# Loads, the roots' product and the narrowing in another order in a recurrent block, and one gate product made earlier

**Trace summary.** One profiled execution on the slowest core, in us unless ns is written; L12 is line 12 of the kernel. 1 busy time (PEld: TensorE's weight loads), 2 busy tenths in 40 slices (PEclk: granted clock), 3 DMA queues, 4 the chain that ended last, 5 costly groups with the idle time before them and its releaser, 6 DMA issues.

```text
span 1993.1 us, 30053 instructions; the slowest of 8 cores (1985.4 to 1993.2 us)
## 1 busy us (share of the span) xinstructions
PE 1876.8 (94%) x11524; PEld 1137.9 (57%) x11598; DVE 1056.3 (53%) x1175; ACT 754.8 (38%) x832; POOL 109.1 (5%) x178
## 2 busy tenths in 40 slices
PE   0899898998979999999999999999999999999996
PEld 0455454554546666666666656566565655656564
DVE  5769686787762111111465463555635556454557
ACT  5488686767872011011223323132231322313244
POOL 0000000000000000000000000000000000000025
PEclk9899899999989999999999999999999999999998
DMA  9957745117335543335664426344253442534304
GB/s 272 266 154 163 159 123 106 35 32 123 67 64 107 92 77 72 64 67 87 144 122 84 81 47 106 67 82 78 50 107 66 83 73 55 106 65 85 70 17 169
DMA packets 40172, 193.62 MB, mean 97 GB/s; under 512 B 3936, under 2 KB 16480, under 8 KB 20832
## 3 DMA queue, kind: packets, MB, share of 16 engines
q0 software_dynamic: 18432, 132.65, 37.7%
q1 hardware_dynamic: 21600, 59.05, 9.2%
HBM read 315.94 MB, written 8.39 MB: 163 GB/s over the span
## 4 chain that ended last, share of the span: by engine, by line
PE 87%; DMA 4%; DVE 3%; issue 2%; ACT 2%; SPq 1%; POOL 0%; DVEq 0%; ACTq 0%; POOLq 0%
PE ps L661 30%; PE ps L412 17%; PE ps L681 12%; PE ps L496 8%; PE ps L457 8%; PE ps L614 6%; PE ps L709 2%; DMA xT<-xpT 1%; PE ps L503 1%; DMA xm<-xmT 1%; DMA xf<-xpT 1%; DMA xt<-xw 1%; PE ps L521 1%; DVE sb_c L1045 1%; DVE xc L1103 1%
## 5 line engine op out<-in xcount | busy, mean ns | idle before, releaser
L661 PE MATMUL ps<-h2T,slab 128*128 128x342 bf16 x4128 | 600.6, 307 | 0.0
L661 PEld LDWEIGHTS ps<-h2T,slab 128*128 128x128 bf16 x4128 | 399.9, 97 | 200.5 <-issue 2.9
L681 PE MATMUL ps<-gated,slab 128*128 128x512 bf16 x1125 | 247.2, 379 | 1.4
L457 PE MATMUL ps<-hT,slab 128*128 128x342 bf16 (+1 forms) x1456 | 230.3, 314 | 12.5 <-ACT sb_c L799 7.9
L412 PE MATMUL ps<-hT,slab 128*128 128x342 bf16 x1536 | 230.5, 308 | 0.0
L1355 DVE TENSOR_TENSOR xr<-ps,xr 128x1024 f32<-128x1024 f32 x144 | 172.2, 1220 | 97.8 <-PE ps L681 97.8
L1323 DVE SCALAR_TENSOR_TENSOR acv<-upv,par_s,acv 128x1024 f32<-128x1024 f32 x88 | 112.8, 1282 | 194.7 <-ACT acv L988 194.6
L457 PEld LDWEIGHTS ps<-hT,slab 128*128 128x128 bf16 x1456 | 143.7, 99 | 98.8 <-issue 19.0
L412 PEld LDWEIGHTS ps<-hT,slab 128*128 128x128 bf16 x1536 | 149.5, 97 | 75.8
L681 PEld LDWEIGHTS ps<-gated,slab 128*128 128x128 bf16 x1152 | 112.7, 98 | 134.7
L496 PE MATMUL ps<-xT,wlx 128*128 128x512 bf16 x751 | 172.0, 386 | 12.8 <-DMA xT<-xpT 11.9
(11 more groups left out here) (137 smaller groups left out, 1813.5 us busy)
## 6 DMA issues: line engine op xcount, KB each, us to landing
slab<-w_up POOLq DMA_DIRECT2D x44, 1024.0 KB, 8.3
slab<-w_inp POOLq DMA_DIRECT2D x36, 1024.0 KB, 9.9
slab<-w_dn POOLq DMA_DIRECT2D x22, 1024.0 KB, 10.8
xt<-xw SPq DMA_DIRECT2D x16, 1024.0 KB, 6.0
xm<-xmT SPq DMA_DIRECT2D x16, 514.0 KB, 15.0
xs<-xmT SPq DMA_DIRECT2D x48, 171.0 KB, 4.4
xf<-xpT SPq DMA_DIRECT2D x16, 512.0 KB, 19.5
wst<-w_lx SPq DMA_DIRECT2D x8, 1024.0 KB, 15.9
```

The lines of the kernel that those rows point to most:

```text
L457: last = pe.matmul(ps[:, bk, 0:c1 - c0], lhsT=wv[:, k, w0:w0 + 128], rhs=hT[:, k, c0:c1], start=(k == 0), stop=(k == KC - 1))
L661: last = pe.matmul(ps[:, 3 * wi + g, 0:GW], lhsT=wv[:, k, wi * 128:wi * 128 + 128], rhs=h2T[:, g, k, :], start=(k == 0), stop=(k == KC - 1))
L681: last = pe.matmul(ps[:, d0 + nb, :], lhsT=wd[cl // 2][:, cl % 2, m * 128:(m + 1) * 128], rhs=gated[H % 2][:, cl, nb * 512:(nb + 1) * 512] ...
```

**Timings so far.**

| what | value |
|---|---|
| median of the runs | 1994.23 us |
| the profiled execution's own time | 1994.91 us |
| its span, slowest core | 1993.1 us |
| spans of the 8 cores | 1985.4 to 1993.2 us |
| TensorE busy | 1876.8 us (94%) |
| VectorE busy | 1056.3 us (53%) |
| ScalarE busy | 754.8 us (38%) |
| last chain, TensorE's share | 87% |
| last chain, DMA's share | 4% |
| TensorE's clock granted, mean of core 7 | 0.984 of 2.4 GHz |

**Computes.**

```
h = rmsnorm(x, g_mix); p = h @ w_in
lru_x, lru_gate, sc_b, sc_c, sc_v, gate_lru, gate_sc = columns of p
xc = causal_dwconv(lru_x, lru_conv_w) + lru_conv_b          # 4 taps
r = sigmoid(xc @ blockdiag(w_a) + b_a); i = sigmoid(xc @ blockdiag(w_x) + b_x)
a = exp(c * r * log sigmoid(lam)); u = sqrt(1 - a*a) * (i * xc)
h_t = a_t * h_{t-1} + u_t                                   # the scan
y_lru = (gelu(lru_gate) * h) @ lru_w_out
y_sc = (sc_b * causal_dwconv(sc_c * sc_v, sc_conv_w)) @ sc_w_out
merged = sigmoid(gate_lru) * y_lru + sigmoid(gate_sc) * y_sc
x = x + merged @ w_o
u2 = causal_dwconv(rmsnorm(x, g_ffn) @ ffn_w_up, ffn_conv_w)
x = x + (silu(gate half of u2) * value half of u2) @ ffn_w_down
out = rmsnorm(x, g_final)
```

**Modification.** Seven things change. (1) The start loads all sixteen `xf` chunks ahead of the weights `wst` 2 and 3, and `wst` 4 to 7 ahead of most rows; ScalarE reads three pieces and scales weights 2 and 3 earlier in its order, VectorE scales weights 4 to 7 in units 0 and 1 and no longer in units 0 to 3. (2) The loads of `xT` stand at earlier places in GpSimd's queue. (3) Two pieces move from units 13 and 21 to 22 and 23, whose gate products use the same PSUM banks as all others. (4) The first half of a window's norm spread moves from the end of one unit to behind the next one's first gate product. (5) In units 24 to 31 VectorE makes the remaining taps and `xcb` of the next unit ahead of this unit's input gate, and in every unit the narrowing stands ahead of the roots' product. (6) The first gate product of the merging stage (three groups of 16 matmuls) is made inside units 29 and 30, and its sigmoid, into a buffer of its own, inside unit 31 on ScalarE. (7) Two weight slabs swap their slots.

```diff
@@ -58,15 +58,15 @@
     rest = list(SC[NSTART:])
     pre = [[rest.pop(0) for _ in range(7)], [rest.pop(0) for _ in range(3)], [rest.pop(0) for _ in range(3)]]
     plan = [[[], [], []] for _ in range(NU)]
-    for i in range(22):
+    for i in range(24):
         plan[i][0].append(rest.pop(0))
-        plan[i][1].append(rest.pop(0))
-        if i in (2, 4, 8, 10, 12, 13, 16, 18, 20, 21):
+        if i < 22:
+            plan[i][1].append(rest.pop(0))
+        if i in (2, 4, 8, 10, 12, 16, 18, 20):
             plan[i][1].append(rest.pop(0))
     assert not rest
     for w in (1, 2):
-        plan[8 * w - 3][2].append(("rs", w, 0))
-        plan[8 * w - 2][0].insert(0, ("rs", w, 1))
+        plan[8 * w - 2][0][0:0] = [("rs", w, 0), ("rs", w, 1)]
     for c in range(8):
         plan[NPRE - 1 + c][2].append(("lg", c, 0))
         plan[NPRE + c][0].append(("lg", c, 1))
...
@@ -154,10 +150,13 @@
         order += [piece(p) for p in PLAN[i][1]]
         for u in lx_units(i):
             order.append((("lx", u), ()))
+        if i == 30:
+            order.append((("ig", 0, 0), ()))
         order += [piece(p) for p in PLAN[i][2]]
     for j in range(16):
         for br in range(2):
-            order.append((("ig", j, br), (("in", 20 + j),) if br == 1 else ()))
+            if j + br:
+                order.append((("ig", j, br), (("in", 20 + j),) if br == 1 else ()))
             order.append((("op", j, br), (("oc", j // 2),) if j % 2 == 1 and br == 1 else ()))
     for g in range(NG):
         for m in range(KC):
...
@@ -188,12 +187,12 @@
 RESULT_NO = {key: n + 1 for n, (key, _) in enumerate(RESULTS)}
 SLAB_LAST = {s: n + 1 for n, (_, slabs) in enumerate(RESULTS) for s in slabs}
 
-SLOT = [j % 2 if j < 12 else (0, 2, 1, 3, 4, 5)[(j - 12) % NSLOT] for j in range(len(SLABS))]
+SLOT = [j % 2 if j < 12 else (0, 2, 3, 1, 4, 5)[(j - 12) % NSLOT] for j in range(len(SLABS))]
 SLOT_USE = [SLOT[:j + 1].count(SLOT[j]) for j in range(len(SLABS))]
 SLOT_BEFORE = [max([i for i in range(j) if SLOT[i] == SLOT[j]], default=None) for j in range(len(SLABS))]
 
 
-XT_AT = {4: ("gx", 3), 5: ("gx", 3), 6: ("lx", 7), 7: ("lx", 7), 8: ("lx", 7), 9: ("lx", 7), 10: ("lx", 15), 11: ("lx", 15)}
+XT_AT = {4: ("lx", 3), 5: ("lx", 3), 6: ("lx", 6), 7: ("lx", 6), 8: ("lx", 7), 9: ("lx", 7), 10: ("lx", 14), 11: ("lx", 14)}
 XT_BEFORE = {}
 for m_, at_ in XT_AT.items():
     j_ = min(j for j in range(2, len(SLABS)) if SLOT_BEFORE[j] is not None and SLAB_LAST[SLABS[SLOT_BEFORE[j]]] > RESULT_NO[at_])
...
@@ -270,6 +269,7 @@
         h2T = at("h2T", [128, NG, KC, GW], BF16, R_C)
         o = R_D
         sgl = at("sgl", [128, W], F32, o + 16512)
+        sgl0 = at("sgl0", [128, W], F32, R_C + 28704)
         tm1 = at("tm1", [128, W], F32, o + 20640)
         xs = [at("xs%d" % i, [128, GW], F32, o + (i * 1376 if i < 8 else O_SC + (i - 8) * 1376)) for i in range(NXS)]
         sq = [at("sq%d" % i, [128, GW], F32, o + (8 + i) * 1376) for i in range(2)]
...
@@ -498,9 +496,22 @@
                         last.then_inc(xT_free, 1)
                 last.then_inc(result, 1)
 
+            def first_gate(g):
+                if g == 0:
+                    wait_slab(("in", 20))
+                    pe.wait_ge(lx_copied, 7)
+                elif g == 2:
+                    pe.wait_ge(lx_copied, 8)
+                wv = slab_view(("in", 20), 16)
+                for k in range(KC):
+                    last = pe.matmul(ps[:, g, 0:GW], lhsT=wv[:, k, 128:256], rhs=hT[:, k, 2 + g * GW:2 + (g + 1) * GW],
+                                     start=(k == 0), stop=(k == KC - 1))
+                if g == 2:
+                    last.then_inc(result, 1)
+
             def gate_matmul(i, which):
                 for g in range(2):
-                    last = pe.matmul(ps[:, gate_bank(i, which) + g, :], lhsT=(gwa, gwx)[which][:, i % 8, :],
+                    last = pe.matmul(ps[:, 4 + g, :], lhsT=(gwa, gwx)[which][:, i % 8, :],
                                      rhs=xcb[:, 512 * g:512 * (g + 1)], start=True, stop=True)
                 last.then_inc(result, 1)
 
...
@@ -545,16 +556,17 @@
                 gate_matmul(i, 0)
                 for p in PLAN[i][0]:
                     piece(p)
-                if gate_bank(i, 1) == 4:
-                    pe.wait_ge(tanh_done, 2 * i + 1)
-                else:
-                    pe.wait_ge(z_done, 24)
-                    pe.wait_ge(tanh_done, 2 * i)
+                pe.wait_ge(tanh_done, 2 * i + 1)
                 gate_matmul(i, 1)
                 for p in PLAN[i][1]:
                     piece(p)
                 for u in lx_units(i):
                     lx_project(u)
+                if i == 29:
+                    first_gate(0)
+                    first_gate(1)
+                if i == 30:
+                    first_gate(2)
                 for p in PLAN[i][2]:
                     piece(p)
 
...
@@ -563,11 +575,10 @@
             for j in range(16):
                 for br in range(2):
                     n = 2 * j + br
-                    wait_slab(("in", 20 + j))
                     if n >= 1:
+                        wait_slab(("in", 20 + j))
                         pe.wait_ge(sig_done, n)
-
-                    project(0, slab_view(("in", 20 + j), 16), hT, KC, col=2, w0=(1 - br) * 128)
+                        project(0, slab_view(("in", 20 + j), 16), hT, KC, col=2, w0=(1 - br) * 128)
                     wait_slab(("oc", j // 2))
                     if n == 0:
                         pe.wait_ge(z_done, 24)
...
@@ -867,19 +877,20 @@
                 read_piece(SC[n], n)
             chunk_squares(3)
             sc_acc(0)
-            for k in range(4, 10):
+            for k in range(4, 9):
                 chunk_squares(k)
-            for n, p in enumerate(PRE[0][4:7]):
-                read_piece(p)
-                chunk_squares(10 + n)
-            for k in range(13, KC):
+            read_piece(PRE[0][4])
+            chunk_squares(9)
+            read_piece(PRE[0][5])
+            read_piece(PRE[0][6])
+            for k in range(10, KC):
                 chunk_squares(k)
             sc_acc(1)
-            tile_squares(8)
             first_rms()
             xc_start(0)
             scale_weights(2)
             scale_weights(3)
+            tile_squares(8)
 
             def decay(i):
                 c = i % 8
...
@@ -908,6 +919,9 @@
                 gate_tanh(i, 1)
                 if acc_place(i, 1) is not None:
                     sc_acc(acc_place(i, 1))
+                if i == NU - 1:
+                    act.wait_ge(result, RESULT_NO[("ig", 0, 0)])
+                    act.activation(out=v3(sgl0[:, :]), in_=ps3(0), func=AF.Sigmoid).then_inc(sig_done, 1)
                 if i >= NPRE:
                     decay(i)
                 if i == 0:
...
@@ -934,7 +948,7 @@
                     xc_start(2)
 
             act.wait_ge(u_done, NU)
-            for n in range(32):
+            for n in range(1, 32):
                 j, br = n // 2, n % 2
                 act.wait_ge(result, RESULT_NO[("ig", j, br)])
                 if br == 1:
...
@@ -1212,13 +1232,14 @@
                 if i == 1:
                     lx_scale(2)
                     keep_state(0)
-                    scale_weights(5)
+                    scale_weights(6)
                 if i + 1 < NU:
                     conv_tap(i + 1, 0)
                 if i >= 2:
                     keep_state(i - 1)
-                if i in (0, 2, 3):
-                    scale_weights(4 + i)
+                if i == 0:
+                    scale_weights(4)
+                    scale_weights(5)
                 if i >= 1:
                     for p in PLAN[i - 1][2]:
                         read_piece(p)
...
@@ -1226,28 +1247,32 @@
                     read_piece(p)
                 if 1 <= i < NU - 2:
                     lx_scale(i + 2)
-                dve.wait_ge(tanh_done, 2 * i + 2)
-                dve.scalar_tensor_tensor(out=ii[q][:, :], in0=ii[q][:, :], scalar=1.0, in1=xc[q][:, :],
-                                         op0=ALU.add, op1=ALU.mult).then_inc(ix_done, 1)
-                if i + 1 < NU:
+                if i < NPRE:
+                    input_gate(i)
                     conv_tap(i + 1, 1)
                     if i + 1 < NPRE:
                         halo_out(i + 1)
-                late = len(PLAN[i][1]) if acc_place(i, 2) is None else PLAN[i][1].index(("sc", acc_place(i, 2), "b", 0))
-                for p in PLAN[i][1][:late]:
-                    read_piece(p)
-                if i + 1 < NU:
+                    if i == 1:
+                        scale_weights(7)
+                    late = len(PLAN[i][1]) if acc_place(i, 2) is None else PLAN[i][1].index(("sc", acc_place(i, 2), "b", 0))
+                    for p in PLAN[i][1][:late]:
+                        read_piece(p)
                     conv_tap(i + 1, 2)
-                for p in PLAN[i][1][late:]:
-                    read_piece(p)
```

(39 more changed lines are left out.)

**Forecast.** TensorE was taken to bound the kernel, carrying 87% of the last chain; 11 + 7 + 4 + 8 = 30 us off 1994 gave 1964 us, 8 in 10 between 1951 and 1979.

**Effect.** The kernel now needs 0.62% less time.

The changed kernel took 1982.16 us, the median of four runs, against 1994.17 us before: the ratio is 0.9938, with a 95% interval of 0.9921 to 0.9955. It is 12 us faster; 30 us were forecast, and the time lies 3 us above the range.

A forecast was written before the change was run, and what follows sets the result against it.

The forecast's parts named there:

- larger waits: TensorE up to the merging stage: narrowed copy 19.3 us, later windows' transfers 11.9, short convolution's evacuation 6.6, norm's spread 4.2.
- The start, forecast at 4 us: Start: chunks landing earlier and pieces read earlier spare about half of the 6.6 us evacuation wait and a little clock.
- the dense stages: Stages behind the changed places: they are dense and keep the summed gain of 30 us.
- The strongest way to slower: Units 0 and 1: VectorE stands for weights 5 to 7, stalling the units 24 us, lower clock behind: 2004 us.
- Unit 5, forecast 11 us: First window: weights scaled by unit 1 and transfers ahead of a slab remove most of the wait, with some clock.
- Unit 13, forecast 7 us: Second window: 7 us gained, with its norm spread no longer waited for.
- The last units, forecast 8 us: Merging stage's gate product fills gaps ahead of units 30 and 31; output product waits for last scan, starts 8 us earlier.
- the clock should then hold: Last units: with the gaps ahead of units 30 and 31 filled, TensorE's clock should hold; no separate size given.

**Why the prediction was wrong.**

The direction was right and the mechanisms in part, and the sum was 18 us too high: 30 us were forecast and 12 measured. The main cause of the measured outcome: the change gains about 24 us, and half of that is given back because ScalarE, in its order, stands for rows that come too late for units that come sooner. A row here is a load of 1 MB (`xt`) whose squares ScalarE sums for the norms of later windows. With the loads of the rows left out of both kernels, the changed one took 1962.4 us and the one before 1986.6, which is 0.9815 and 0.9933 of the kernel before with its rows on the same chip, 24 us apart (15 to 32); with rows they took 1982.2 and 1994.2 us (0.9938), 12 us apart (9 to 16). The changed kernel with its rows loaded, but with nobody waiting for them, came to 0.9841 (0.9797 to 0.9884).

The forecast began from four "larger waits" of TensorE up to the merging stage, and that reading was incomplete: two larger ones at the start, of 36.9 and 9.4 us, stand in the same view of TensorE's waits. They were 37.8 and 8.6 us after the change, so the sum lost nothing by it.

- **The start, forecast at 4 us and counted as kept.** The start gained 7.6 us, more than forecast: most of it where TensorE waited for the evacuation of pieces, 6.6 us before and 1.1 after. The step that failed is that units 0 to 5 would keep it; what they could lose was put at nothing. They lasted 86.0 us instead of 76.5, so they gave back 9.5 us. The order that brought the weights forward put the next row behind two of them and gave the units 8 us less until they reached its squares. ScalarE stood 6.62 us for row 9 ahead of unit 0's root, 3.46 us for row 10 ahead of unit 1's tanh, 4.11 us for row 12, and TensorE behind it 5.67 and 2.08 us, with 4.20 us behind the first for a piece that takes 2.48 at full clock (0.74 of 2.4 GHz granted over 135 to 145 us). Without the rows, and also with the rows loaded but not waited for, these units took 75.0 us. So here the standing cost it, not the bytes. What the forecast said of the dense stages held: the lead was 12.6 us at the first product of block 1 and 12.5 us at the end.
- On that order the Trainium skill ("Perfetto Trace Analysis", section "Tensor Engine Instruction (MATMUL, LD_WEIGHTS)") says that ScalarE and VectorE work through their queue strictly first in, first out. The trace agrees: the root of unit 0, whose input was there at 120.4 us, began at 131.65 us, behind the row's squares.
- **The strongest way to slower that the forecast gave, VectorE standing in units 0 and 1 for the weights,** didn't happen in the changed kernel: none of its waits in these units is for a weight. It exists all the same: with the weights between the rows again and the chunks first, VectorE stood 11.54 us for weight 4, units 0 to 5 took 86.2 us, and the kernel 0.9948 of the time before. The forecast had the right kind of cost, one engine held in its order by a late load, at the wrong engine, and did not ask who else reads from that queue. Its price of 2004 us isn't worked out: the stand of 24 us that it names gives 1988 us added to 1964, and 2018 added to 1994.
- **Unit 5, forecast 11 us; from its gate product to unit 6's second one the stage gained 2.3 us.** The weights were scaled by 151 us and the first transfers left then, 25 us sooner, as forecast. The step that failed is that most of the wait would go with that. The last quarter of the window goes into a buffer that TensorE is still reading, and left only when TensorE was halfway through the projection that it makes in unit 4, at 197.17 us (195.28 before), and it was waited for 4.76 us. At the same time ScalarE stood 8.62 us for the window's last row, as it had for 9.12 us before the change; the reciprocal and the spread came late behind it, and waits of 0.85 and 2.29 us with a lower clock behind them (4.06 us for a piece, 0.83 of 2.4 GHz granted over 220 to 230 us) followed. The forecast had no term for that row. Without rows the stage took 22.2 us instead of 28.3; with the rows loaded but not waited for 25.4. So on the slowest cores some 3 us each go with the standing (and the squares) and with the bytes; over the eight cores the last two stages overlap (18.6 to 22.4 and 20.0 to 26.2 us), and the parts are not settled closer.
- On those bytes, the Trainium skill ("DMA: Bandwidth & Descriptors", section "Issuing engines are not separate DMA queues") says that transfers run on the same 16 DMA engines and interleave, whichever engine started them. The runs are in line with it: in the changed kernel with nobody waiting for rows, the waits for GpSimd's transfers were 2.9 to 12.4 us on the eight cores with the rows' loads, which SyncE issues, and none to 5.8 us without those loads.
- **Unit 13, forecast 7 us with its spread no longer waited for.** The stage to unit 14's second gate product gained 3.5 us, and of that some 2.3 us are a piece moved out of unit 13, which the forecast had left out of the sum and which came back in unit 22. The transfers are still waited for, 3.81 us where it was 3.19, and ScalarE still stands for the window's last row, 7.83 us where it was 7.95. The spread's wait of 4.2 us for the reciprocal became 0.87 us, but its halves now stand side by side, and the next piece waits for VectorE's copy of the first, 2.36 us. With the first half alone put back where it was, the two waits for the copy shrank from 4.6 to 2.2 us in all; the time was 0.9926 of the time before against 0.9938, which the intervals don't tell apart.
- **The last units, forecast 8 us.** The kernel before with only the new order around the narrowing and the earlier gate product gained 6.2 us (3.6 to 8.8), and 5.4 us of it lie in the last units of its trace. The mechanism was as forecast: the narrowed copy is no longer waited for, the gate product fills the gaps, and the output product waits for the last scan. The size was off: units 30 and 31 now each wait 2.1 us for the gelu's evacuation, where it was 1.2 us in unit 30 alone, and the forecast's "the clock should then hold" failed twice behind stands. A piece of 2.48 us took 4.16 and a product of 3.68 us took 5.17, with the granted clock at 0.83 of 2.4 GHz over 580 to 590 us and at 0.89 over 590 to 605 us.

**What to carry to other kernels.**

When a load is moved forward in an in-order queue, list every reader of what it passes, on all engines, and check each against the time at which it will be reached once the stage is faster; a wait that cost nothing can land on the path when everything around it comes 8 us sooner. An engine that does side work in its order (here sums for a later norm) can hold the main chain when that work's load is late, even if it is far from being the busiest (ScalarE was busy 38% of the span). Price a removed wait by the second-latest thing at the same place, not by zero: in unit 5 that was a row for which ScalarE had stood 9.12 us all along.

**What the runs showed of the hardware that was not expected.**

The same program stood very differently for its transfers on different cores: over 105 to 360 us in the changed kernel, core 0 (span 1967.5 us)

```profile
PE ps L442 <- DVE small L1052: 7.2, 2, 4.0
PE ps L514 <- ACT rr L850: 5.9, 2, 5.6
PE ps L494 <- DMA xT<-xpT: 2.4, 2, 1.5
```

against core 7 (span 1977.5 us)

```profile
PE ps L494 <- DMA xT<-xpT: 10.7, 2, 6.0
PE ps L514 <- ACT rr L850: 7.6, 3, 6.0
PE ps L455 <- DVE RS L1084: 4.6, 2, 2.4
```

Before the change the spans of the cores lay within 7.8 us, after it within 13.2 (1967.5 to 1980.7), and the time is that of the slowest. The waits go by pairs of neighbours: in this execution cores 0, 2, 4 and 6 waited 2.4 to 3.7 us for these transfers and cores 1, 3, 5 and 7 waited 8.6 to 10.7 us. Which core of a pair is ahead changes from one execution to the next, but in each of the four executions of the changed kernel the four shortest spans were one of each pair (0 and 1, 2 and 3, 4 and 5, 6 and 7), 4.2 to 13.2 us ahead of the other. The wait for ScalarE's tanh is on all of them, 5.7 to 8.1 us. Why one core's transfers land sooner than its neighbour's was not tried.
